# Second attention of a two-block hybrid stack, taken two heads at a time with all values made first

**Profiler page.** One profiled execution on the slowest core, in us unless ns is written; L12 is line 12 of the kernel. 1 busy time (PEld: TensorE's weight loads), 2 busy tenths in 40 slices (PEclk: granted clock), 3 DMA queues, 4 the chain that ended last, 5 costly groups with the idle time before them and its releaser, 6 DMA issues.

```text
span 1658.1 us, 22494 instructions
## 1 busy us (share of the span) xinstructions
PE 1562.1 (94%) x7038; PEld 1210.1 (73%) x7038; DVE 929.7 (56%) x1341; ACT 590.8 (36%) x967; POOL 690.3 (42%) x340
## 2 busy tenths in 40 slices
PE   6998967999999999999979999999999999999997
PEld 4765634878888888778757777666687888888885
DVE  5299976476372636875677324555355566554122
ACT  3321265242231323322675324555333323222222
POOL 1588844434445444434324342111343444444442
PEclk7999979999999999989999999999999999999998
DMA  5589810235555555514223222111132233333332
GB/s 192 151 184 201 203 53 25 83 104 175 158 165 165 153 163 155 163 51 110 72 68 83 73 84 56 32 32 41 52 99 78 86 92 101 92 98 96 94 92 85
DMA packets 277726, 176.63 MB, mean 107 GB/s; under 512 B 32370, under 2 KB 262130, under 8 KB 275626
## 3 DMA queue, kind: packets, MB, share of 16 engines
q1 hardware_dynamic: 277674, 175.98, 38.3%
HBM read 173.29 MB, written 5.80 MB: 108 GB/s over the span
## 4 chain that ended last, share of the span: by engine, by line
PE 48%; issue 31%; POOL 11%; DVE 4%; DMA 3%; ACT 2%; SPq 1%; POOLq 0%; DVEq 0%; ACTq 0%
PE ps L1778 13%; PE ps L1780 12%; PE ps L1779 12%; POOL WL L602 9%; PE ps L1983 2%; DMA vb<-bv_dram 2%; PE ps L1963 2%; POOL kvp L630 1%; PE ps L1973 1%; PE ps L2153 1%; PE ps L2020 1%; PE ps L1994 1%; DVE scanned L1309 1%; SPq L448 1%; ACT LP L855 1%
## 5 line engine op out<-in xcount | busy, mean ns | idle before, releaser
L602 POOL TENSOR_TENSOR WL<-Wraw,WH 128x1024 fp32r<-128x1024 f32 (+2 forms) x245 | 574.4, 2345 | 877.0 <-ACT WH L713 877.0
L1778 PE MATMUL ps<-actH,WH 128*128 128x512 f32 x1272 | 510.4, 401 | 33.6 <-POOL WL L602 13.0
L713 ACT ACTIVATE WH<-Wraw 128x1024 fp32r<-128x1024 f32 (+2 forms) x245 | 247.3, 1010 | 741.7 <-PE ps L1780 659.8
L1780 PE MATMUL ps<-actH,WL 128*128 128x512 f32 x1272 | 498.6, 392 | 0.0
L1779 PE MATMUL ps<-actL,WH 128*128 128x512 f32 x1272 | 498.6, 392 | 0.0
L1778 PEld LDWEIGHTS ps<-actH,WH 128*128 128x128 f32 x1272 | 240.6, 189 | 115.9 <-issue 26.5
L1780 PEld LDWEIGHTS ps<-actH,WL 128*128 128x128 f32 x1272 | 240.6, 189 | 51.5
L1779 PEld LDWEIGHTS ps<-actL,WH 128*128 128x128 f32 x1272 | 241.0, 189 | 49.3 <-issue 1.9
L1778 PE MATMUL ps<-UH,WH 128*128 128x512 f32 x576 | 229.0, 397 | 6.9 <-DVE T L1649 4.0
L1780 PE MATMUL ps<-UH,WL 128*128 128x512 f32 x576 | 226.7, 394 | 0.0
L1779 PE MATMUL ps<-UL,WH 128*128 128x512 f32 x576 | 225.2, 391 | 0.0
(11 more groups left out here) (221 smaller groups left out, 1522.0 us busy)
## 6 DMA issues: line engine op xcount, KB each, us to landing
Wraw<-in_w_ff SPq DMA_DIRECT2D x64, 512.0 KB, 4.0
Wraw<-in_w_in SPq DMA_DIRECT2D x56, 512.0 KB, 4.0
wada<-in_w_ada SPq DMA_DIRECT2D x64, 384.0 KB, 4.0
Wraw<-in_w_up SPq DMA_DIRECT2D x44, 512.0 KB, 3.8
vb<-bv_dram SPq DMA_DIRECT2D x64, 256.0 KB, 4.6
Wraw<-in_w_down SPq DMA_DIRECT2D x16, 448.0 KB, 3.4
Wraw<-in_w_proj_rnn SPq DMA_DIRECT2D x16, 320.0 KB, 3.0
Wraw<-in_w_proj_mla SPq DMA_DIRECT2D x8, 512.0 KB, 3.7
```

The lines of the kernel that those rows point to most:

```text
L602: nc.gpsimd.tensor_tensor(WL[slot][:, 0:kts, :], Wraw[slot][:, 0:kts, :], WH[slot][:, 0:kts, :].bitcast(F32), ALU.subtract).then_inc(s_lo, 1)
L713: A(WH[slot][:, 0:kts, :], Wraw[slot][:, 0:kts, :], ACT.Copy).then_inc(s_hi, 1)
L1778: MM(o, wh, ah, start=first, stop=False)
L1780: return MM(o, wl, ah, start=False, stop=last)
```

**Timings so far.**

| what | value |
| --- | --- |
| median of three runs | 1660.48 us (1659.19 to 1663.90) |
| time of the profiled execution | 1659.91 us |
| its span on the core | 1658.1 us |
| mean granted TensorE clock | 0.976 |
| TensorE matmul busy | 1562.1 us, 94% |
| TensorE weight load busy | 1210.1 us, 73% |
| VectorE busy | 929.7 us, 56% |
| ScalarE busy | 590.8 us, 36% |
| GpSimd busy | 690.3 us, 42% |

**Reference program.**

```python
def causal_block_attention(q, k, v):      # Dk = 96, Dv = 64, Q_BLOCK = 128
    ...
    def one_block(args):
        qi, blk = args
        s = jnp.einsum('bqhd,bkhd->bhqk', qi, k).astype(jnp.float32) * scale
        qpos = blk * Q_BLOCK + jnp.arange(Q_BLOCK)
        mask = kpos[None, :] <= qpos[:, None]
        s = jnp.where(mask[None, None], s, -jnp.inf)
        p = jax.nn.softmax(s, axis=-1).astype(v.dtype)
        return jnp.einsum('bhqk,bkhd->bqhd', p, v)
...
# second_block: D_MODEL 1024, Q_LORA 384, KV_LORA 256, QK_NOPE 64, QK_ROPE 32, V_HEAD 64, H 16
        q = (rmsnorm_2(q_lat, q_norm_g[l]) @ w_uq[l]).reshape(B, S, H, QK_NOPE + QK_ROPE)
        q_rope = rotary(q[..., QK_NOPE:], positions)
        q = jnp.concatenate([q[..., :QK_NOPE], q_rope], axis=-1)
        kv = (rmsnorm_2(kv_lat, kv_norm_g[l]) @ w_ukv[l]).reshape(B, S, H, QK_NOPE + V_HEAD)
        k_nope, v = kv[..., :QK_NOPE], kv[..., QK_NOPE:]
        k_r = jnp.broadcast_to(rotary(k_rope, positions)[:, :, None, :], (B, S, H, QK_ROPE))
        k = jnp.concatenate([k_nope, k_r], axis=-1)
        y_mla = causal_block_attention(q, k, v)
        merged = (jax.nn.sigmoid(g_rnn) * (y_rnn @ w_proj_rnn[l])
                  + jax.nn.sigmoid(g_mla) * (y_mla @ w_proj_mla[l]))
        x = x + gate1 * (merged @ w_out[l])
```

**Change tried.**

- All values are made first, as a phase of their own (gVal): the latent is the stationary operand and the weights move, so that the result has tokens on the partitions. Eight PSUM banks take four token blocks by 1024 value columns; ScalarE and VectorE evacuate four banks each. The value transposes of each head are gone.
- The heads are taken in eight pairs. A pair's weights are one block of nine DMA pieces (seven for queries, two for keys). The keys of both heads come from one product with 128 outputs; the even head's key parts lie at partitions 0 to 63 and the odd head's at 64 to 127, with the rotary part on the other side.
- The scores rotate over three PSUM banks. ScalarE copies the transposed weights of the even head and VectorE those of the odd head; GpSimd normalises the even head and VectorE the odd one.
- The weighting alternates between the two heads, whose outputs lie in the two column halves of the array (partitions 0 to 63 and 64 to 127 of one bank).
- The projection's first two blocks are begun inside the last pair: their first six K tiles ahead of the last transposes, the seventh ahead of the last weighting, the eighth after `keep_clock`.
- All loops over pairs are written out in full.

The diff, without the placement of the buffers and with long removed stretches cut (the removed functions stand in the listing above):

```diff
-        gHead = Phase(N_MLA, counted=False)
+        gVal = Phase(KVT, counted=False)
+        gHead = Phase(N_MLA // 2, counted=False)
         gPM = Phase(KT)
         gOut2 = Phase(KT)
         gUp = Phase(2 * FT, counted=False)
         gDown = Phase(KT, DOWN_KS)
+
+        M_PAIRS = N_MLA // 2
+
+        def m_score_bank(p, i, e):
+
+            return 2 + (2 * TB * p + 2 * i + e) % 3
...
-                         + [(gX, 1), (gGate, 1), (gLat, 1), (gRope, 3), (gPR, 1), (gHead, 4), (gPM, 1), (gOut2, 1),
+                         + [(gX, 1), (gGate, 1), (gLat, 1), (gRope, 3), (gPR, 1), (gVal, 1), (gHead, 9), (gPM, 1), (gOut2, 1),
...
             wuq, wukv = wcols("w_uq_2", 0, QT), wcols("w_ukv_2", 0, KVT)
-            stream(gHead, 2, N_MLA // 2, lambda i, j, slot: [
-                (Wraw[slot][:, 0:QT, 0:QKD], wuq[:, :, ds(2 * QKD * i + QKD * j, QKD)]),
-                (Wraw[slot][:, 0:QT, QKD:QKD + half], wuq[:, :, ds(2 * QKD * i + (QKD * j + NOPE + half), half)]),
-                (Wraw[slot][:, 0:QT, QKD + half:P], wuq[:, :, ds(2 * QKD * i + (QKD * j + NOPE), half)]),
-                (Wraw[slot][:, QT:QT + KVT, :], wukv[:, :, ds(2 * P * i + P * j, P)])])
+            for k in range(KVT):
+                slot = gVal.slot(k)
+                load(gVal.n0 + k, slot, [(Wraw[slot][:].rearrange("p k (a c) -> p (k a) c", c=VH),
+                                          wukv[:, k, :].rearrange("p (h c) -> p h c", c=NOPE + VH)[:, :, NOPE:])])
+            for p in range(M_PAIRS):
+                slot = gHead.slot(p)
+                q_even, q_odd, keys = (Wraw[slot][:, a:b, :] for a, b in ((0, QT), (QT, 2 * QT), (2 * QT, KT)))
+                at = 2 * QKD * p
+                rope = at + QKD + NOPE
+                load(gHead.n0 + p, slot, [
+                    (q_even[:, :, 0:QKD], wuq[:, :, at:at + QKD]),
+                    (q_even[:, :, QKD:QKD + half], wuq[:, :, at + NOPE + half:at + QKD]),
+                    (q_even[:, :, QKD + half:P], wuq[:, :, at + NOPE:at + NOPE + half]),
+                    (q_odd[:, :, 0:ROPE], wuq[:, :, rope:rope + ROPE]),
+                    (q_odd[:, :, ROPE:ROPE + half], wuq[:, :, rope + half:rope + ROPE]),
+                    (q_odd[:, :, ROPE + half:2 * ROPE], wuq[:, :, rope:rope + half]),
+                    (q_odd[:, :, 2 * ROPE:P], wuq[:, :, at + QKD:at + QKD + NOPE])]
+                    + [(keys[:, k, :].rearrange("p (e c) -> p e c", e=2),
+                        wukv[:, k, 2 * P * p:2 * P * (p + 1)].rearrange("p (e c) -> p e c", e=2)[:, :, 0:NOPE])
+                       for k in range(KVT)])
...
-            def heads(i):
-                for j in range(2):
-                    low(2 * i + (gHead.n0 + j), gHead.slot(j), QT + KVT)
-            repeat(pool, N_MLA // 2, heads)
-            for ph in (gPM, gOut2):
-                lows(ph, 2, KT // 2)
+            lows(gVal, KVT, 1)
+            lows(gHead, 2, 1)
+
+            def m_normalize(p, i):
+
+                n, off = (i + 1) * P, i * (i + 1) // 2 * P
+                pool.wait_ge(S("m_recip"), TB * p + i + 1)
+                nc.gpsimd.tensor_scalar(LP2[:, p % 2, 0, off:off + n], LP2[:, p % 2, 0, off:off + n],
+                                        astat[:, 2, p % 2, i, 0:1], None, ALU.mult).then_inc(S("m_normed0"), 1)
+
+            for p in range(M_PAIRS):
+                low(gHead.n0 + p + 2, gHead.slot(p + 2))
+                for i in range(TB):
+                    m_normalize(p, i)
+            lows(gPM, 2, KT // 2 - 1, first=2)
+            lows(gOut2, 2, KT // 2)
             low(gUp.n0, gUp.slot(0))
...
-            def head_high(s, par):
-                sem, v = landed(gHead, par)
...
+            highs(gVal, KVT, 1)
+            high(gHead, 0, gHead.n0, landed(gHead, 0))
+            for b in range(0, 2 * TB, 2):
+                act.wait_ge(S("m_valued"), b + 1)
+                A(Vtok[b // 2][:, 0:SEQ], ps[:, b, :], ACT.Copy).then_inc(S("m_v_even"), 1)
+            high(gHead, 1, gHead.n0 + 1, landed(gHead, 1))
+
+            def keys_evac(p):
+
+                for e in range(2):
+                    q = slice(NOPE * e, NOPE * (e + 1))
+                    act.wait_ge(S("m_k_made"), p + 1)
+                    A(Kp[q, e, :], ps[q, 1, :], ACT.Copy).then_inc(S("m_k_ready"), 1)
+
+            def m_exp(p, i, e):
+
+                n, off = (i + 1) * P, i * (i + 1) // 2 * P
+                act.wait_ge(S("m_logits"), 2 * TB * p + 2 * i + e + 1)
+                A(LP2[:, p % 2, e, off:off + n], LP2[:, p % 2, e, off:off + n], ACT.Exp,
+                  bias=astat[:, 0, p % 2, i, e:e + 1], scale=-1.0, accum_out=astat[:, 1, p % 2, i, e:e + 1]
+                  ).then_inc(S("m_exp"), 1)
+
+            def m_turned(p, i):
+
+                act.wait_ge(S("m_turned"), 2 * TB * p + 2 * i + 1)
+                A(PT2[0][:, 0:i + 1, i * P:(i + 1) * P], ps[:, 5, 0:(i + 1) * P].rearrange("p (k q) -> p k q", q=P), ACT.Copy
+                  ).then_inc(S("m_pt0"), 1)
+
+            keys_evac(0)
+            for p in range(M_PAIRS):
+                if p >= 2:
+                    pair_high("m", p - 2, UH)
                 for i in range(TB):
-                    exps("m", LP2, s, par, i)
-                    if not (isinstance(s, int) and s == 0):
...
+                    m_exp(p, i, 0)
+                    m_exp(p, i, 1)
+                    if p >= 1:
+                        m_turned(p - 1, i)
+                    if i == 1 and p + 2 < M_PAIRS:
+                        high(gHead, p + 2, gHead.n0 + p + 2, landed(gHead, p + 2))
+                    elif i == 1:
+                        high(gPM, p + 2 - M_PAIRS, gPM.n0 + p + 2 - M_PAIRS, landed(gPM, p + 2 - M_PAIRS))
+                if p + 1 < M_PAIRS:
+                    keys_evac(p + 1)
+            pair_high("m", M_PAIRS - 2, UH)
             for i in range(TB):
-                turned("m", PT2, N_MLA - 1, i)
-            highs(gPM, 2, 1)
-            pair_high("m", N_MLA // 2 - 1, UH)
+                m_turned(M_PAIRS - 1, i)
+            pair_high("m", M_PAIRS - 1, UH)
...
-            def value_rows(s):
-
...
+            for b in range(1, 2 * TB, 2):
+                dve.wait_ge(*((S("m_valued"), b + 1) if b < 2 * TB - 1 else (s_mm, gVal.n0 + KVT)))
+                V.tensor_copy(Vtok[b // 2][:, SEQ:], ps[:, b, :]).then_inc(S("m_v_odd"), 1)
+
+            def query_evac(p, e):
+
+                dve.wait_ge(*((S("m_q_made"), p + 1) if e == 0 else (s_mm, gHead.n0 + p + 1)))
+                V.tensor_tensor(Qp[:, e, :], ps[:, 0, :], CS[e][:], ALU.mult).then_inc(S("m_q_ready"), 1)
+
+            def m_maximum(p, i, e):
+
+                n, off = (i + 1) * P, i * (i + 1) // 2 * P
+                dve.wait_ge(S("m_scored"), 2 * TB * p + 2 * i + e + 1)
+                V.tensor_tensor_reduce(LP2[:, p % 2, e, off:off + n], ps[:, m_score_bank(p, i, e), 0:n],
+                                       strip[:, (TB - 1 - i) * P:SEQ], -(QKD ** -0.5), BIG, ALU.add, ALU.min,
+                                       astat[:, 0, p % 2, i, e:e + 1]).then_inc(S("m_logits"), 1)
+
+            def m_recips(p, i):
+
+                n, off = (i + 1) * P, i * (i + 1) // 2 * P
+                dve.wait_ge(S("m_exp"), 2 * TB * p + 2 * i + 2)
+                V.reciprocal(astat[:, 2, p % 2, i, :], astat[:, 1, p % 2, i, :]).then_inc(S("m_recip"), 1)
+                dve.wait_ge(S("m_recip"), TB * p + i + 1)
+                V.tensor_scalar(LP2[:, p % 2, 1, off:off + n], LP2[:, p % 2, 1, off:off + n], astat[:, 2, p % 2, i, 1:2], None,
+                                ALU.mult).then_inc(S("m_normed1"), 1)
+
+            def m_turned(p, i):
+
+                dve.wait_ge(S("m_turned"), 2 * TB * p + 2 * i + 2)
+                V.tensor_copy(PT2[1][:, 0:i + 1, i * P:(i + 1) * P], ps[:, 6, 0:(i + 1) * P].rearrange("p (k q) -> p k q", q=P)
+                              ).then_inc(S("m_pt1"), 1)
+
             query_evac(0, 0)
-
-            def ahead(s, par):
...
+            query_evac(0, 1)
+            for p in range(M_PAIRS):
+                for i in range(TB):
+                    m_maximum(p, i, 0)
+                    m_maximum(p, i, 1)
+                    if p >= 1:
+                        m_turned(p - 1, i)
+                    if i > 0:
+                        m_recips(p, i - 1)
+                    if i == 1 and p >= 2:
+                        pair_low("m", p - 2, UL, UH)
+                m_recips(p, TB - 1)
+                if p + 1 < M_PAIRS:
+                    query_evac(p + 1, 0)
+                    query_evac(p + 1, 1)
+            pair_low("m", M_PAIRS - 2, UL, UH)
+            for i in range(TB):
+                m_turned(M_PAIRS - 1, i)
+            pair_low("m", M_PAIRS - 1, UL, UH)
...
-            pe.wait_ge(s_ev, gPR.b0 + KT)
-
...
+            for k in range(KVT):
+                slot = gVal.slot(k)
+                pe.wait_ge(s_lo, gVal.n0 + k + 1)
+                for b in ((*range(2, 2 * TB), 0, 1), range(2 * TB))[k]:
```

(201 more changed lines are left out.)

58 lines of the change are left out of this document (3 added, 55 removed).

**After the run.** Faster: a run takes 1.3% less time than it did.

The changed kernel takes 1637.63 us (median of four executions, 1637.53 to 1640.32) against 1659.84 us before on the same chip (four executions, 1658.90 to 1663.90): 0.9866 of the time before, with a 95% interval of 0.9852 to 0.9880, or 22.2 us less. The profiled execution took 1640.32 us, span 1638.5 us, mean granted clock 0.973.

The account below looks back on a forecast made before the run. The prediction took TensorE to set the time in the second attention, busy for all of a 20 us stretch. Its terms, 34 - 14 + 5 - 3 - 2 = 20 us less, gave 1640 us, range 1630 to 1652.

Parts of the forecast that it names:

- At best 34 us, from TensorE's rows alone: Second attention: dropped value transposes (2 x 1.03 us) and the shared weighting (2.2 us) save at best 4.3 us per pair.
- 14 us of waits for VectorE's and ScalarE's copies: Second attention's pairs: each transposed row waits for a copy ScalarE takes behind two exponentials, 1.7 us per pair, 14 us.
- Early merging gives 5 us back and costs 3 at its handover: Last pair: merging hides waits, about 5 us back; two blocks ending together expose the next block's rounding, 3 us.
- 2 us for slower loads at the start: Start of the second attention: the nine-piece and 256-byte loads cost about 2 us.
- The rival with 1665 us: Second attention: VectorE's list does not overlap the products, 20.2 us per pair; slower loads and handover too; slower's chance 0.04.

**Why the prediction was right, and where its terms were wrong.**

The forecast was 1640 us, 20 us less; the measured time is 1637.6, 22.2 us less. The main cause of the outcome is the one that was named: TensorE set the pitch of the second attention, and the change takes TensorE work out of it. A pair of heads fell from 20.66 to 15.25 us. Of these 5.4 us, 2.30 are the weighting, which now does both heads in the time of one; 2.06 are the value transposes; 1.37 are six products, which come back once as the value phase of 48 products (11 us, so no gain); and 0.33 are given back in waits. Both savings were undone one by one. With eight small matmuls per pair in place of the transposes the kernel took 1655.8 us, 18.1 us more. With the two heads weighted one after the other it took 1649.3 us, 11.7 us more.

Step by step:

- **At best 34 us, from TensorE's rows alone: right.** The transposes' 1.03 us per head came back in full when work of that size was put in (2.12 us per pair). The weighting of a pair takes 2.30 us, and even and odd head start 0.01 us apart (1158.73 and 1158.74 us in the timeline). The Trainium skill says the same on its page "TensorE: Matmul & The Clock Gate", section "Why this matters for your kernels": small outputs put at different PSUM partitions land in different column groups and run concurrently. The trace agrees: the matmuls of two heads take 2.30 us where those of one took 2.30 before. What alternating alone is worth is less than the whole 2.3 us: in the other order the weighting takes 3.86 us, since the end of one head and the start of the next overlap anyway.
- **14 us of waits for VectorE's and ScalarE's copies: wrong, by far the most mis-sized term.** I took 1.7 us per pair. Scores and transposes take 7.45 us per pair, against 7.12 for the same work of two heads before (3.56 each), so the waits cost some 0.33 us per pair, under 3 us in all. VectorE's and ScalarE's lists are shorter than the forecast's 10.9 and 10.5 us per pair (9.88 and 8.79 of 15.3), and well below TensorE's 14.93. That three score banks, and transposes that belong to the pair before, keep TensorE ahead of them is my reading; no run changed either. A dependence that one can draw is not yet a wait.
- **Early merging gives 5 us back and costs 3 at its handover: wrong in sign.** I misread a row: the weighting that stood 2.2 us waiting and lasted 3.48 us was the last but one, not the last. It lies ahead of the merging, which therefore could not hide its wait, and 1.94 us of it are still there after the change. The last weighting itself had waited only 0.78 us. Merging fills about 1.2 us of waits: 2.3 us stand among the last transposes and weighting when both blocks are merged behind them, and 1.0 in the changed kernel. The handover costs a 3.1 us wait for the next low part, as forecast, and then 1.6 us more, because the granted clock is 0.57 for the 3.9 us behind that wait. With the two blocks merged after the last weighting (both kernels with the buffers at their old addresses, but not on the same chip) the time fell from 1631.1 to 1627.5 us. The intervals of these two ratios overlap (0.9811 to 0.9845 and 0.9776 to 0.9828), so it is the trace, twice with a stage 5.1 to 5.2 us shorter, 1.5 of them a clock dip that comes and goes, that carries this; the early merging costs about 3.7 us net.
- **2 us for slower loads at the start: not seen.** ScalarE waits 5.2 us for the first pair's nine pieces, but TensorE is in the value phase then. Its own waits between the recurrent projection and the first scores are 0.3 and 1.0 us, no longer than the two of just under 1 us (0.95 and 0.96) that stood there before.
- **Not in the sum at all: the buffers moved.** Dropping a 128-byte tile shifted all buffers behind it, and 1,728 products that read UH and UL went from 0.2289 to 0.2333 us each. With 128 spare bytes in its place the step was 0.2289 us again and the kernel took 1631.1 us. The change is worth 28.9 us with these buffers at unchanged addresses, and 6.5 of them were lost, nearly all in stages that its idea does not touch.

So the mechanism was right, but that the total came out within 2.4 us of the forecast was luck, because errors cancelled: 11 us too much for waits and 2 for loads, against about 6 us too little for the cost of the merging and 6.5 for the addresses. The rival with 1665 us, in which VectorE's list does not overlap with the products, was refuted by the pitch of 15.25 us against its 20.2.

**What to carry to other kernels.**

Where one engine is busy for the whole of a stage, as TensorE is here, price a change by that engine's rows first, and do not charge large waits for engines whose lists are well shorter than its own; then undo each saving alone to see that it arrives. Before a wait is booked as one that new work will fill, check that the new work is issued ahead of it. When blocks share double-buffered weights, do not let two blocks end together: whoever interleaves them pays the next block's preparation in the open, and the clock dip behind it. After an edit of the buffer plan compare the step of matmuls in stages that were not edited, and give large moving operands a fixed alignment of their own, so that a small tile ahead of them cannot move them.

**What the runs showed of the hardware that I had not expected.**

The step of a 512-column float32r product changed with the place of its buffers. By the placement in the kernels' text, UH, the moving operand, begins 77,376 bytes behind actH in each partition before the change, 77,248 after it, and 77,312 with 64 spare bytes. Taken from the last multiple of 256, these distances are 64, 192 and 0 bytes, and the steps were 0.2289, 0.2333 and 0.2266 us; actH itself, which never moved, had 0.2266 to 0.2267. UL lies 45,056 bytes behind UH and so at the same place within 256 bytes; the stationary weights never moved. Over 1,728 products the changed kernel took 1631.1 us with 128 spare bytes (the old place), 1637.6 with none and 1627.8 with 64. Why the place matters was not tried; that it is the place within 256 bytes, and not another property of these three layouts, rests on three points and one forecast that held.

The clock dip was the other surprise. Seven kernels have the change, alone or with an edit. In all of them TensorE waits 1.94 us ahead of the last weighting but one, and the same wait was followed by a granted clock of 0.57 or 0.66 in two kernels and 1.00 in five others; in the kernel before the change the wait there was 2.17 us and the clock behind it 0.65 (1170.3 to 1173.7 us), which is why that weighting lasted 3.48 us and not 2.37. Behind the wait of 3.1 us it was 0.56 to 0.69 in each of the five kernels that have it. A single trace does not tell a dip that an edit brings from one that happened to fall there.
